# Turn-back of the scanned states on GpSimd, and the mix, prefix and cell stages of a hybrid trunk rearranged

**Profile.** The page is one execution under the profiler, slowest core; times in us unless marked ns, Lnnn a source line. Parts: engine busy times, 40 slices in busy tenths (PEclk is TensorE's granted clock), DMA queues, the critical chain, the costliest instruction groups (busy, mean ns, idle before and its releaser), DMA issues. The chain is left out here.

```text
span 1310.1 us, 16302 instructions; the slowest of 8 cores (1285.1 to 1310.1 us)
## 1 busy us (share of the span) xinstructions
PE 1057.5 (81%) x5753; PEld 857.2 (65%) x5753; DVE 810.1 (62%) x1544; ACT 456.3 (35%) x952; POOL 353.8 (27%) x427
## 2 busy tenths in 40 slices
PE   2489999999989989999937854987536599599677
PEld 2167888888867767777727754887525487497445
DVE  6574765567738999999947832431138543555564
ACT  3477332222322323222234541222124333552362
POOL 0300002365555545555410120110058000000030
PEclk9689999999998989999959986988868699698779
DMA  8942334444564554555446557884252242262002
GB/s 246 339 127 69 90 107 139 130 129 150 145 168 140 170 166 132 164 165 171 123 154 227 145 159 167 209 195 124 53 116 73 57 142 65 66 206 66 1 16 81
DMA packets 185872, 176.65 MB, mean 135 GB/s; under 512 B 58440, under 2 KB 153600, under 8 KB 184640
## 3 DMA queue, kind: packets, MB, share of 16 engines
q1 hardware_dynamic: 121696, 106.90, 28.8%
q10 hardware_dynamic: 59712, 51.28, 13.1%
q0 software_dynamic: 4384, 17.44, 5.0%
HBM read 134.04 MB, written 41.54 MB: 134 GB/s over the span
## 5 line engine op out<-in xcount | busy, mean ns | idle before, releaser
L1003 PE MATMUL pg<-hT,w_hl 128*128 128x512 f32 (+1 forms) x384 | 150.2, 391 | 12.2 <-DVE hT L879 8.7
L1004 PE MATMUL pg<-hT,w_hl 128*128 128x512 f32 (+1 forms) x384 | 144.8, 377 | 0.0
L1005 PE MATMUL pg<-hT,w_hl 128*128 128x512 f32 (+1 forms) x384 | 144.8, 377 | 0.0
L1649 DVE TENSOR_TENSOR slab_parts<-slab_raw,slab_parts 128x1024 fp32r<-128x1024 f32 (+1 forms) x80 | 74.4, 955 | 94.5 <-ACT slab_parts L1642 94.4
L1368 DVE SCALAR_TENSOR_TENSOR s_region<-m_blk,cols,s_region 128x512 f32<-128x512 f32 x96 | 116.6, 1216 | 3.4
L1116 PE MATMUL p_bank<-hT,w_hl 128*128 128x512 f32 x256 | 106.8, 417 | 14.7 <-DVE w_hl L1110 10.8
L1117 PE MATMUL p_bank<-hT,w_hl 128*128 128x512 f32 x256 | 103.2, 403 | 0.0
L1118 PE MATMUL p_bank<-hT,w_hl 128*128 128x512 f32 x256 | 102.3, 400 | 0.0
L1642 ACT CAST slab_parts<-slab_raw 128x1024 fp32r<-128x1024 f32 (+1 forms) x80 | 64.9, 838 | 99.8 <-PE j_out L146 45.8
L884 DVE TENSOR_TENSOR w_hl<-w_raw,w_hl 128x512 fp32r<-128x512 f32 x50 | 38.8, 797 | 86.9 <-ACT w_hl L678 86.5
L1003 PEld LDWEIGHTS pg<-hT,w_hl 128*128 128x128 f32 x384 | 73.4, 191 | 27.6 <-issue 12.9
(11 more groups left out here) (540 smaller groups left out, 2556.5 us busy)
## 6 DMA issues: line engine op xcount, KB each, us to landing
w_raw<-in_ev_w_in SPq DMA_DIRECT2D x50, 256.0 KB, 3.8
ada_and_rows<-in_ada_w POOLq DMA_DIRECT2D x64, 192.0 KB, 4.0
arena<-in_ada_w SPq DMA_DIRECT2D x8, 1024.0 KB, 18.0
u_d<-stage ACTq DMA_DIRECT2D x32, 256.0 KB, 2.7
s5w_d<-gate_sums ACTq DMA_DIRECT2D x32, 256.0 KB, 3.3
s_region<-u_d SPq DMA_DIRECT2D x64, 128.0 KB
s_wt<-s5w_d SPq DMA_DIRECT2D x32, 256.0 KB
m_d<-m_blk ACTq DMA_DIRECT2D x32, 256.0 KB, 3.9
```

The lines of the kernel that those rows point to most:

```text
L1003: nc.tensor.matmul(out, w[:, 0, k, :], x[:, 0, k, :], start=(k == 0), stop=False)
L1004: nc.tensor.matmul(out, w[:, 0, k, :], x[:, 1, k, :], start=False, stop=False)
L1005: last = nc.tensor.matmul(out, w[:, 1, k, :], x[:, 0, k, :], start=False, stop=(k == KC - 1))
L1649: last = self.nc.vector.tensor_tensor(to(p[:, 1]), of(self.raw[i % self.RAW][:]), to(p[:, 0]).bitcast(F32), ALU.subtract)
```

**Old kernel.**

- time, median of 3 runs: 1311.16 us (1309.89 to 1312.03)
- profiled execution: time, and span of its slowest core: 1312.14 us, 1310.1 us
- spans of the 8 cores: 1285.1 to 1310.1 us
- mean granted TensorE clock of the slowest core: 0.896 of full speed
- PE busy, share of the span: 1057.5 us (81%)
- DVE (VectorE) busy: 810.1 us (62%)
- ACT (ScalarE) busy: 456.3 us (35%)
- POOL (GpSimd) busy: 353.8 us (27%)
- moved by DMA: 176.65 MB, mean 135 GB/s

**Reference program.**

```python
def s5_mixer(u, ...):                       # 64 groups of 16 channels, 64 complex states each
    xs = scan of  x_t = a_bar * x_{t-1} + b_bar u_t
    y = einsum('btgn,gpn->btgp', xs, c_mat).real
    y = gelu(y + d_skip * u)
    return y * sigmoid(y @ w_glu)

def mlstm_cell(q, k, v, log_i, log_f):      # 4 heads of 256, chunks of 128 tokens
    def step(carry, inp):
        c_st, n_st, m_st = carry
        b = cumsum(lf)
        d_log = where(tri, b[:, None] - b[None, :] + li[None, :], -inf)
        m_t = maximum(b + m_st, max(d_log, -1))
        s = (q @ k.T) * exp(d_log - m_t)
        g = exp(b + m_st - m_t)
        num = s @ v + g * (q @ c_st)
        den = sum(s) + g * (q @ n_st)
        h = num / maximum(abs(den), exp(-m_t))
        m_new = maximum(b[-1] + m_st, max(b[-1] - b + li))
        w_k = exp(b[-1] - b + li - m_new)
        decay = exp(b[-1] + m_st - m_new)
        c_new = decay * c_st + k.T @ (w_k * v)     # 256 x 256 state
        n_new = decay * n_st + k.T @ w_k           # key sums
        return (c_new, n_new, m_new), h

def s5_mlstm_layer(hn, ...):
    s5_u, s5_z, m_in, m_z = split(hn @ w_in, 4)
    y_s5 = s5_mixer(s5_u) * silu(s5_z)
    xc = silu(causal_conv(m_in)); q, k = xc @ wq, xc @ wk; v, o = m_in @ wv, sigmoid(m_in @ wo)
    y_m = (rmsnorm(o * mlstm_cell(q, k, v, gates)) + skip * xc) * silu(m_z)
    return concat(y_s5, y_m) @ w_out
```

**Modification.**

- Scan: the four VectorE operations that turn the scanned states back (two products of 128x96, a difference and a sum of 128x48) become GpSimd operations, issued for step g-1 behind the table of step g.
- Mix: the loads of the own tokens and of the gate `z` wait until two and four GLU slabs are used; the small constants are fetched by GpSimd's queue and not ScalarE's; six modulation pieces are taken in place of ten, and four of them ahead of or among the gate work; the first two chunks of the prefix are fetched once 14 of the 28 products are done, into the space of operands that are no longer read.
- Cell masks: the row of running maxima is no longer stored to DRAM and read back as a broadcast in the cell. TensorE spreads it over the partitions with a matmul against a column of the identity (12 matmuls in the mix), VectorE subtracts it from the causal mask there, and ScalarE takes the exponentials in the prefix (chunks 7 to 9).
- Prefix: the two arrays of a chunk have a semaphore each, and SyncE issues their loads; the wk and wv loads are spread over chunks 1 to 4 and four weight slabs over chunks 5 to 8; 16 modulation pieces in place of 12. The key sums are formed as two rows per chunk (a column of ones against 128x512) in place of eight columns, and turned to columns at the end over a copy by ScalarE and eight small matmuls.

```diff
+                def turn_back(j):
+
+                    turned = cs[j % 2][:, ::-1]
+                    pool.wait_ge(scanned, 2 * j + 2)
+                    nc.gpsimd.tensor_tensor(wo[0], zz[:, :, own], cs[j % 2][:, :, own], ALU.mult).then_inc(back, 1)
+                    nc.gpsimd.tensor_tensor(wo[1], zz[:, :, own], turned[:, :, own], ALU.mult).then_inc(back, 1)
+                    pool.wait_ge(back, 2 * j + 2)
+                    if j:
+                        pool.wait_ge(y_done, j)
+                    nc.gpsimd.tensor_tensor(cz[:, 0], wo[0][:, 0], wo[0][:, 1], ALU.subtract).then_inc(z_ready, 1)
+                    nc.gpsimd.tensor_tensor(cz[:, 1], wo[1][:, 0], wo[1][:, 1], ALU.add).then_inc(z_ready, 1)
+                    pool.wait_ge(z_ready, 2 * j + 2)
...
+                    if g:
+                        turn_back(g - 1)
+                turn_back(G2 - 1)
...
+                    if j:
+                        v.wait_ge(scanned, 2 * j)
+                        v.wait_ge(back, 2 * j)
...
                     for a_, done in ((0, re), (1, im)):
                         v.wait_ge(step.sem, done)
-                        last = step.add(nc.vector.tensor_tensor_scan(zz[:, a_, 1:], radius, zz[:, a_, 1:], 0.0, ALU.mult, ALU.add))
-                    v.wait_ge(step.sem, last)
-
-                    re = step.add(tt(wo[0], zz[:, :, own], cs[e][:, :, own], ALU.mult))
-                    im = step.add(tt(wo[1], zz[:, :, own], turned[:, :, own], ALU.mult))
-                    v.wait_ge(step.sem, re)
-                    if j:
-                        v.wait_ge(y_done, j)
-                    tt(cz[:, 0], wo[0][:, 0], wo[0][:, 1], ALU.subtract).then_inc(z_ready, 1)
-                    v.wait_ge(step.sem, im)
-                    tt(cz[:, 1], wo[1][:, 0], wo[1][:, 1], ALU.add).then_inc(z_ready, 1)
-                    v.wait_ge(z_ready, 2 * j + 2)
+                        nc.vector.tensor_tensor_scan(zz[:, a_, 1:], radius, zz[:, a_, 1:], 0.0, ALU.mult, ALU.add).then_inc(scanned, 1)
...
-    def store_runs(self, queue):
-        queue.wait_ge(self.q_ready, 1)
-        queue.dma_start(self.m.gb_d, self.run[:]).then_inc(self.stored, 16)
...
+        if part[0] == "mask":
+            c = part[1]
+            v.wait_ge(self.run_spread, c + 1)
+            v.wait_ge(self.m.causal_ready, 2)
+            tt(m.pm[c], m.causal.unsqueeze(1).broadcast_to([P, MH, MC]), self.whole_bank.rearrange("p (h t) -> p h t", h=MH), ALU.subtract).then_inc(self.bank_read, 1)
...
+        if part[0] == "mask":
+            c = part[1]
+            pe.wait_ge(self.bank_read, c + 1)
+            for h in range(MH):
+                r = NMC * h + PC + c
+                last = nc.tensor.matmul(self.whole_bank[:, h * MC:(h + 1) * MC], self.m.ident[0:R, r:r + 1].broadcast_to([R, P]), self.run[:],
+                                        start=True, stop=True, skip_group_check=True)
+            last.then_inc(self.run_spread, 1)
...
-VECTOR_PIECE, PREFIX_PIECE, CELL_PIECE, PIECES = 0, 10, 22, 4 * KC
+VECTOR_PIECE, PREFIX_PIECE, CELL_PIECE, PIECES = 0, 6, 22, 4 * KC
...
+def load_m_chunk(m, queue, c):
+
+    queue.dma_start(m.min[c % 2][:], m.m_d.rearrange("(k p) (c t) -> c p k t", p=P, t=MC)[c]).then_inc(m.m_chunk_in[c % 2], 16)
+
+
+def load_x_chunk(m, queue, c):
+
+    queue.dma_start(m.xin[c % 2][:], m.xc_d.rearrange("(k p) (c t) -> c p k t", p=P, t=MC)[c]).then_inc(m.x_chunk_in[c % 2], 16)
...
-                gates.store_runs(sp)
                 slabs.load_to(sp, 20)
-                sp.wait_ge(gates.stored, 16)
+                sp.wait_ge(done, 2 * 7)
+                for c in range(2):
+                    load_m_chunk(m, sp, c)
+                    load_x_chunk(m, sp, c)
...
                 gates.load_gates(pool)
+                gates.load_constants(pool)
+                causal = m.spare[:, NT * MH * MC:NT * MH * MC + MC]
+                nc.gpsimd.memset(causal, 0.0).then_inc(causal_ready, 1)
+                pool.wait_ge(causal_ready, 1)
+                nc.gpsimd.affine_select(out=causal, in_=causal, compare_op=ALU.is_ge, fill=NEG, base=0,
+                                        pattern=[[1, MC]], channel_multiplier=-1).then_inc(causal_ready, 1)
+                nc.gpsimd.memset(m.ada_sum, 0.0).then_inc(m.aw_used, 1)
+                pool.wait_ge(glu_used, 2)
                 pool.dma_start(xraw, own(m.xc_d)).then_inc(x_in, 16)
                 for j in range(2):
                     own_piece(pool, j)
+                pool.wait_ge(glu_used, 4)
                 pool.dma_start(zt, m.z_d.rearrange("(w k p) t -> w p k t", w=2, p=P)[1]).then_inc(z_in, 16)
                 for j in range(2):
                     pool.wait_ge(u_lo, 2 * j + 2)
                     own_piece(pool, j + 2)
-                nc.gpsimd.memset(m.ada_sum, 0.0).then_inc(m.aw_used, 1)
                 for i in range(PREFIX_PIECE):
...
-                gates.load_constants(act)
...
                 slabs.rest(v, 14)
+                modulate_by_vector(m, v, 0)
+                modulate_by_vector(m, v, 1)
                 gates.vector(v, "diagonal")
                 slabs.rest(v, 15)
                 gates.vector(v, "columns")
-                for c in range(PREFIX_PIECE):
-                    modulate_by_vector(m, v, c)
+                modulate_by_vector(m, v, 2)
+                modulate_by_vector(m, v, 3)
+                for c in range(NT):
+                    gates.vector(v, ("mask", c))
+                modulate_by_vector(m, v, 4)
+                modulate_by_vector(m, v, 5)
...
-                            if g == 20:
+                            if g == 18:
                                 gates.tensor(pe, "columns")
+                            if g in (21, 23, 25):
+                                gates.tensor(pe, ("mask", (g - 21) // 2))
...
-                for c in range(2):
-                    chunk(sp, c)
-
-                for j, name in enumerate(("m_wk", "m_wv")):
-                    for h in range(MH):
-                        sp.wait_ge(outer_done, MH * j + h + 2)
-                        sp.dma_start(wkv[j][:, h], a[name][0, h].rearrange("(k p) e -> p k e", p=P)).then_inc(w_in, 16)
+                for c in range(PC - 2):
+                    sp.wait_ge(t_done, 4 * c + 3)
+                    load_m_chunk(m, sp, c + 2)
+                    sp.wait_ge(t_done, 4 * c + 4)
+                    load_x_chunk(m, sp, c + 2)
+                    if 1 <= c <= MH:
+                        for j, name in enumerate(("m_wk", "m_wv")):
+                            sp.dma_start(wkv[j][:, c - 1], a[name][0, c - 1].rearrange("(k p) e -> p k e", p=P)).then_inc(w_in, 16)
+                    if 5 <= c < 9:
+                        slabs.load_to(sp, OUT_SLAB + c)
                 slabs.load_to(sp, OUT_SLAB + Slabs.PARTS + Slabs.RAW)
...
-                        if half and c + 2 < PC:
-                            chunk(act, c + 2)
...
+                    if 7 <= c < 7 + NT:
+                        for h in range(MH):
+                            nc.scalar.activation(m.pm[c - 7][:, h, :], m.pm[c - 7][:, h, :], ACT.Exp, bias=m.gcol[:, PC + c - 7, 0, h:h + 1])
                 act.wait_ge(outer_done, PC)
+                for r in range(2):
+                    nc.scalar.copy(row_sums[:, r * 512:(r + 1) * 512], nsum[32 * r:32 * r + 1, :]).then_inc(sums_read, 1)
...
-                    if c and PREFIX_PIECE + c - 1 < CELL_PIECE:
-                        modulate_by_vector(m, v, PREFIX_PIECE + c - 1)
-                v.wait_ge(outer_done, PC)
+                    if c:
+                        modulate_by_vector(m, v, PREFIX_PIECE + c - 1 + (c - 1) // 3)
+                        if c % 3 == 0:
+                            modulate_by_vector(m, v, PREFIX_PIECE + c + (c - 1) // 3)
+                v.wait_ge(sums_done, MH + 1)
...
-                        last = mm(nsum[:, 2 * h + e:2 * h + e + 1], x, m.ones[:, 0:1], start=(c == 0 and h == 0 and e == 0), **ends)
                     if h == MH - 1:
-                        last.then_inc(outer_done, 1)
+                        for r in range(2):
+                            rows_sum = mm(nsum[32 * r:32 * r + 1, :], m.ones[:, 0:1], xw[c % 2][:, r * 512:(r + 1) * 512], start=(c == 0), **ends)
+                        rows_sum.then_inc(outer_done, 1)
...
+                pe.wait_ge(sums_read, 2)
                 for h in range(MH):
-                    pe.wait_ge(sums_read, h + 1)
+                    for e in range(2):
+                        at = h * HD + e * P
+                        last = mm(nsum[:, 2 * h + e:2 * h + e + 1], row_sums[:, at:at + P], m.ones[0:1, 0:1],
+                                  start=True, stop=True, skip_group_check=True)
+                last.then_inc(sums_done, 1)
+                for h in range(MH):
+                    pe.wait_ge(sums_read, 2 + h + 1)
...
-                    sp.dma_start(gb[c][:], m.gb_d.rearrange("(h c) t -> c h t", h=MH)[PC + c].partition_broadcast(P)).then_inc(gb_in, 16)
```

(68 more changed lines are left out.)

1 line of the change is left out of this document (removed).

**Forecast.** The stages follow one another, so no other stage hides what the four touched stretches lose. The terms 18 + 3 + 24 + 8 + 3 - 6 give 50 us saved, hence 1260 us, between 1242 and 1278.

**After the run.** New time over old: 0.947, so faster.

The changed kernel takes 1242.4 us (median of 10 runs) against 1311.6 us for the one before (10 runs of the same period); the ratio is 0.947, with a 95% interval of 0.9444 to 0.9496. It is 69 us faster, 1.4 times the 50 us that were forecast, and stands just inside the lower edge of the stated range (1242 to 1278).

What follows compares the result with a forecast made beforehand.

Steps and rivals of the forecast that it cites:

- Idle time ahead of the prefix: Start of the prefix, TensorE idle 23.4 us: fewer modulation pieces and two chunks fetched early leave some 5 us, 18 us saved.
- The cell: Start of the cell: TensorE's 28.3 us wait goes as broadcast read and masks leave the chain; 24 us saved.
- the reserve: Start of the cell: 24 us counted, not 28, because the first chunk of xc must still land within the first steps.
- The scan: Scan: VectorE loses 0.7 us of work per step; TensorE, nearly as full, gives only short waits and slow clock, 8 us saved.
- The rival, GpSimd too late for TensorE: Scan: GpSimd delivers states late, TensorE waits 2 us or more per step, 64 us lost, 1325 us; chance of slower 0.03.
- The mix: Mix: slabs come earlier, but twelve more matmuls are carried; 3 us saved.
- The prefix: Prefix behind its start: key sums lose about 6 us, other chunk waits give 3 us back; 3 us longer.
- the key sums: Prefix: two row products take 1.7 us a chunk against 1.1 us for eight columns, turning adds 2 us; about 6 us lost.
- the waits: Prefix: the other waits on chunks, 18.8 us in five, come from a nearly full DMA with unchanged load; 3 us back.

**Why the prediction was right in sign and size, and where its terms missed.**

The forecast was 1260 us, between 1242 and 1278, a gain of 50 us; the kernel took 1242.4 us, a gain of 69 us. That it fell inside the range was luck: it did so by less than 1 us, where the measured ratio is known to some 3 us. The main cause of the measured outcome is that two stretches in which TensorE had nothing to do are gone: 22 us ahead of the prefix (24.2 us idle before, 2.0 us after) and 28 us in the cell (107.6 us from its first product to the join before, 79.9 us after). The rest is mainly 8 us in the scan and 7 us in the prefix.

**Idle time ahead of the prefix: 18 us forecast, 22 us measured.** The reasoning was that ten modulation pieces arriving one after the other held the stage open, and that the chunks were requested only after it. It holds: with the two first chunks requested in the prefix again, the kernel took 7 us more, and the other 15 us or so go with the shorter tail of pieces, of which the trace of the kernel before shows 16 us behind the mix's last product on its slowest core. The term was small because 5 us were set aside for the block change and VectorE's weights. The block change takes 2.0 us, and the first transposes need no weights, so the weights run beside them.

**The cell: 24 us forecast, 28 us measured.** The forecast took TensorE's wait of 28.3 us, behind the broadcast read of the running maxima, as the cost, and held 4 us back because it expected the first chunk of xc to be the next thing waited for. The read did more harm than its own wait shows. Measured up to its last product for the output (`xp_aa`), the cell fell by 30 us, from 85.6 to 55.5 us, and 2 us came back behind that product. With three such reads put back and used by no instruction, this span was 69.4 us: on the slowest core the loads of xc behind them landed 25.1 us after their issue and not 12.1 us, and ScalarE, which works in order, stood 22.9 us before the first (11 us on the core with the shortest wait). With the reads also waited for, it was 78.6 us. So of the 30 us, 14 are what the reads do to the loads behind them, some 9 the wait (6 by the kernels' times, not resolved), and some 7 are left for the masks' own work in the cell, by subtraction and not shown. The step that missed is the reserve: once the reads were gone, ScalarE waited for the first chunk of xc 0.5 us at most, on one core.

**The scan: 8 us forecast, 8 us measured, but for a reason that was not the one given.** The forecast said that VectorE sheds 0.7 us per step and TensorE can take only its short waits from that. The taps (the convolution's three operations per step) tell another story. They took 1216 ns each before and 748 ns after, 45 us of VectorE's time, although nothing about them was changed. Before, GpSimd built its rotation table just while they ran, released by the end of VectorE's turn-back, as in this step, whose taps run from 488.74 to 492.72 us:

```profile
488.78 1.09 POOL L1310 TENSOR_TENSOR s_region<-s_circles 128x512 f32<-128x512 f32 x1 [4.99 <-DVE s_region L1348]
489.95 1.07 POOL L1312 TENSOR_TENSOR s_region<-s_region 128x256 f32<-128x256 f32 x1
490.98 1.18 POOL L1313 TENSOR_TENSOR s_region<-s_region 128x256 f32<-128x256 f32 x1
```

Now the turn-back, 3 us of small operations on GpSimd, runs beside them, and does not slow them. With the turn-back on VectorE again, the taps had a median of 1102 ns, and the kernel took 10 us more. With the turn-back on VectorE and only the table held back until the taps were done, the median was 752 ns and the scan 280.4 us, against 279.1 us in the changed kernel and 287.2 us before. So nearly all of the gain can be had by keeping the table's long operations away from the taps, without moving any work; the move with the table left beside the taps was not run. The way from the taps to TensorE is in its waits too: it waited for a split of weights that VectorE does behind the taps (`w_hl`) 8.8 to 12.3 us between 400 and 650 us before, 4.9 to 6.2 us with only the table held back, and not at all in the changed kernel. First the kernel before, then the one with the table held back (us in total, times, longest):

```profile
PE p_bank L1116 <- DVE w_hl L1110: 10.8, 6, 3.7
PE p_bank L1115 <- DVE w_hl L1109: 5.9, 7, 1.0
```

The size came out right since TensorE is the limit in both accounts: after the change VectorE waits for it at the head of nearly every step, as this wait from 410 to 645 us in the changed kernel shows (us in total, times, longest).

```profile
DVE s_region L1343 <- PE p_bank L1435: 38.8, 28, 2.1
```

The Trainium skill, SBUF — State Buffer, section "Who interferes with whom", states that "a DVE instruction with two SBUF inputs contends with a GpSimd instruction that reads SBUF". The traces agree: the taps read two SBUF tensors and slow from 0.75 to 1.1 us and more beside the table, and the rotation's product that takes one input from PSUM has 0.68 us beside the table and without it. Beside the turn-back it is GpSimd that pays: its first product of 128x96 took 0.75 us at the median, 0.38 us at its fastest, while the taps kept theirs.

**The rival, GpSimd too late for TensorE: it did not come.** It asked for 2 us or more of waiting per step. TensorE waited 2.5 us for GpSimd's two last operations from 410 to 645 us in all on the slowest core (on three other cores one more wait, of 5.0 us, came at the end of the scan), since the turned states are needed only after a block of 24 products.

**The mix: 3 us forecast, nothing measured** (87.3 and 87.1 us). The slabs do not come to TensorE sooner by enough: its wait for them fell from 23.4 to 18.4 us on the slowest cores, and the twelve mask products, three groups of 1.16 us, took most of that up. What held the rest was not tried.

**The prefix: 3 us longer forecast (6 us for the key sums, 3 us back from the waits), 7 us shorter measured.** This is the step that went the wrong way. By its own figures, 1.7 us against 1.1 us a chunk over 13 chunks and 2 us at the end, the forecast should have said 10 us for the key sums and not 6, and 46 us in all. The two row products of a chunk were priced as if they ran one after the other, at 1.7 us; they take 0.96 us together. Their outputs lie in partitions 0 and 32, and that they run side by side is the reading that fits. With the sums as columns again the chunk loop took the same time, 95.9 against 96.4 us, while the end of the stage was 4 us shorter, 24.7 against 28.9 us: the key sums do cost, but behind the loop. The loop itself fell from 108.4 to 96.4 us, where 3 us less waiting was counted. The DMA was not as full before as the forecast said: over the prefix it was busy 0.67 of the time and moved 160 GB/s, and after the change 0.77 and 176 GB/s. TensorE's waits on chunks behind the first fell from some 16 to 11 us. Its granted clock over the prefix rose from 0.91 to 0.95 of full speed, and its busy time fell from 116 to 109 us. Which part of the change did that is open. Undone one by one, the early chunks, the requests by SyncE, the separate waits for the two arrays and the key sums left the loop at 96 to 97 us; the old spread of the weight and slab loads took it to 89.9 us, so by this span the new spread costs 6 us (with the old one the granted clock over the prefix was 0.99 and TensorE's busy time 105 us). Not undone were the new division of the modulation pieces and any two parts together.

**What to carry to other kernels.**

Ask of an engine that is nearly full what the others do beside its slow instructions: an unchanged instruction that takes 1.2 us where its fastest takes 0.75 us is waiting inside, and starting the neighbour's work 2 us later gave nearly as much here as taking work away. The loads that replicate a few short rows to all partitions cost more here than their own wait, since what was queued behind them came late as well; a small matmul against a column of the identity did the same job for 12 instructions in a stage with room. The idle stretches at the start of two stages gave the two largest terms, with the right cause, 18 us for 22 and 24 us for 28, and both fell short by a reserve that was held back for what would be waited for next.

**What the runs showed of the hardware.**

- A VectorE operation that reads two SBUF tensors of 128x512 takes 0.75 us alone and 1.1 to 1.7 us beside GpSimd's operations of 128x512 and 128x256 on SBUF. Beside its operations of 128x96 and 128x48 it stayed at 0.75 us, and those took longer instead (128x96: 0.38 us at the fastest, 0.75 us at the median). Beside the long ones a copy of three columns went from 0.16 to 1.05 us. The same engine's product with an input in PSUM stayed at 0.68 us.
- Three broadcast reads of 256 KB from four rows of 128 numbers held up the 512 KB loads behind them from 12.1 to 25.1 us on the slowest cores, with no engine using what they bring.
- Two float32 products of one column against 128x512, with outputs in partitions 0 and 32, ran in 0.96 us together, while a head's two products of 128 columns against 128x256 took 0.96 us as well. The Trainium skill, TensorE: Matmul & The Clock Gate, Part 3 (packing small matmuls), states that tiles of the array with different column positions compute at the same time. The pace here agrees; a single such product alone was not run.
